# A hybrid decoder layer on one core: the samples' stage without large GpSimd instructions, a merging stage that opens on half of its products, and two last stages joined into one

## The edit

1. **Samples.** POOL keeps only four memsets: the keys' product for the first dilation and the diagonal of delta are DVE's. The bias rows move behind the spreading of q, are all copied by ACT, and reach the heads' layout straight from SBUF (`head_rows`), not through HBM; their store to HBM moves behind the loads. SP's loads stand in another order, and each dilation's keys have a semaphore. PE's state products stand ahead of the turning of the key sums. The softmax, the values' products and the picking stand ahead of the spreading of delta and the 32 updates, which are last; the values' copies go by quarters. The states are stored head by head.
2. **Merging.** PE opens with the first four parts (the heads) of products 0 to 3, turns 0 to 2 standing between them, then adds the other four parts. POOL's program alternates `split_w(j)` and `scale(j)` for j below 5. The first heads are loaded right behind the first weights and are split first.
3. **Down projection and embedding gate** are one function with one block. The gate's tiles lie over tiles of the down projection that are no longer read. In the last block of the down projection SP loads p, `w_ple_proj`, x and two tiles of `w_ple_gate`, and the engines split them; PE goes from its last product to the projection of p, and the mean of the last block stands behind two of these.

```diff
 samples, POOL
-            pool.wait_ge(q_copied, NSAMP)
-            pool.wait_ge(keys_loaded, 16 * NV)
-            times_q(pool, 0).then_inc(first_times_q, 1)
-            pool.wait_ge(delta_done, 1)
-            pool.tensor_tensor(diag[:, :, :], ident[:, :]...broadcast_to([P, HB, P]), along(delta[:, :], P), ALU.mult).then_inc(diag_done, 1)
 samples, DVE
-            widen_bias(dve)
-            copy_bias_even(dve)
             dve.wait_ge(new_loaded, 48)
...
+            for i, n in enumerate((1, 2, 0)):
+                kv = keys[0:KEYS[n], n, :]
+                dve.wait_ge(keys_loaded[n], 16)
+                dve.tensor_tensor(kv, kv, qrow[0:KEYS[n], :], ALU.mult).then_inc(keys_times_q, 1)
+                dve.wait_ge(keys_times_q, i + 1)
                 dve.tensor_reduce(cols[0:KEYS[n], n, :], ..., AX_X, ALU.add).then_inc(cols_done, 1)
 merging, PE
-            for i in tiles(0):
-                turn(i)
+            for j in range(MIX_BANKS - 1):
+                products(0, j, 0, HEADS)
+                if j < 3:
+                    if j == 0:
+                        pe.wait_ge(const_loaded, 32)
+                    turn(j)
+            products(0, 0, HEADS)
+            products(0, 1, HEADS)
+            products(0, MIX_BANKS - 1, 0, HEADS)
+            for j in range(2, KD):
+                if j in (2, 4, 6):
+                    turn(3 + (j - 2) // 2)
+                if j < MIX_BANKS:
+                    products(0, j, HEADS)
+                else:
+                    products(0, j)
 joined stage, SP, last block of the down projection
+                    if j == 1 and not more:
+                        sp.wait_ge(a_lo_done, NB * KH)
+                        load_p(0)
+                        load_wp()
+                        load_gx(0, 0)
+                    if j == 5 and not more:
+                        load_wg(0)
+                        load_wg(1)
 joined stage, PE
-            mean(NB - 1)
+                for j in range(LEAD):
+                    project(b, j, first)
+                if first:
+                    mean(LAST)
```

More of the change, by code:

```diff
@@ L1273, in store @@
         for v in range(NV):
-            for copies in copied:
-                sp.wait_ge(copies, 2 * v + 2)
+            sp.wait_ge(copied, 4 * v + 4)
             dst = t["bias_flat"][v].rearrange("(q r) -> q r", r=ROWS + 1)[:, 0:ROWS]
@@ L1295, in pair_sums, with copy @@
         return ps[:, 4 + 2 * (n % 2):6 + 2 * (n % 2), 0:384]
[L1297 to L1303, removed]
+    def copy(act):
+        for n in range(4 * NV):
             act.wait_ge(summed, n + 1)
-            act.activation(pair(n), pair_sums(n), ACT.Copy).then_inc(copied[1], 1)
+            act.activation(pair(n), pair_sums(n), ACT.Copy).then_inc(copied, 1)
     def sum_rows(pe):
@@ L1315, in sum_rows, with head_rows @@
             m.then_inc(summed, 1)
-        for copies in copied:
-            pe.wait_ge(copies, 2 * NV)
-    return load, store, finish, widen, copy_even, copy_odd, sum_rows
+        pe.wait_ge(copied, 4 * NV)
+    def head_rows(sp, into, first, last, signal):
+        sp.wait_ge(copied, 4 * NV)
+        for h in range(AH):
+            sp.dma_start(into[h:NBH:AH, :, :], rows[h:NBH:AH, :, h, first:last]).then_inc(signal, 16)
+    return load, store, finish, widen, copy, sum_rows, head_rows
 HB = HEADS * NSAMP
@@ L1542, in _ @@
             pe.matmul(ps[:, 1, 0:HB], ones[:, :], kq_prod[:, :], start=True, stop=True).then_inc(dots, 1)
+            pe.wait_ge(state_loaded, 16 * HEADS)
+            pe.wait_ge(rows_copied, 1)
+            for c in range(HB):
+                m = pe.matmul(ps[:, 2, 2 * c:2 * c + 2], state[:, c, :], kq[:, c, :], start=True, stop=True)
+            m.then_inc(kqs_done, 1)
             for i, n in enumerate((1, 2, 0)):
@@ L2012, in mean, with products @@
                 pe.matmul(mean_ps[:, 0:width(b)], ones_mean[:, :], acc[:, 0:width(b)], start=True, stop=True).then_inc(means_done, 1)
-            def products(b, j):
+            def products(b, j, first=0, last=KD):
                 n = b * KD + j
-                if b == 0:
+                if b == 0 and first == 0:
                     pe.wait_ge(w_lo_done, j + 1)
@@ L2019, in products @@
                     pe.wait_ge(bank_read, n - MIX_BANKS + 1)
-                for k in range(KD):
+                for k in range(first, last):
                     if j == 0 and k == 0:
@@ L2130, in merge_and_weigh @@
                 weigh(i + 1)
+            low_heads()
             weigh(0)
@@ L2625, in block_work @@
                         evacuate(b, j - 1)
+                    if j == KD - 3 and last:
+                        split_p(0)
+                        split_wp()
                     if j == KD - 1:
```

785 lines of the change are left out of this document (390 added, 395 removed).

## The computation

```python
h = rmsnorm(x, g_pre_mix); proj = h @ w_in            # q,k,v of the delta rule | gate z | beta, decay | q,k,v of the attention
o_dn = rmsnorm(gated_delta(silu(conv(qkv_dn)), beta, g), g_dn_out) * silu(z)      # 4 heads of 128
o_at = merge_by_denominator(attention over (128,1), (512,4), (2048,16))           # 8 heads of 64, window and dilation
x = x + rmsnorm(concat(o_dn, o_at) @ w_out, g_post_mix)
gt, up = split(rmsnorm(x, g_pre_ffn) @ w_gate_up)
x = x + rmsnorm((silu(gt) * up) @ w_down, g_post_ffn)                             # 2816 hidden columns
x = x + rmsnorm(sigmoid(x @ w_ple_gate) * (p @ w_ple_proj), g_ple)                # embedding gate
# samples, delta rule, per head:   s = s*exp(g);  delta = (v - k@s)*beta;  s = s + outer(k, delta);  o = q @ s
# samples, attention: scores of q with gathered cached keys + bias row, softmax, times gathered cached values
```

## Where the time went without the edit

| | us |
|---|---|
| median of 3 runs | 3841.65 (3839.93 to 3842.64) |
| the profiled execution | 3840.81 |
| its span, first to last instruction | 3839.0 |
| PE busy in the span | 3418.6 (89%) |
| DVE, ACT, POOL busy | 1667.2, 1198.5, 840.7 |

### Profiler output for the unedited kernel

One profiled execution on the slowest core, in us unless ns is written; L12 is line 12 of the kernel. 1 busy time (PEld: TensorE's weight loads), 2 busy tenths in 40 slices (PEclk: granted clock), 3 DMA queues, 4 the chain that ended last, 5 costly groups with the idle time before them and its releaser, 6 DMA issues. The chain is left out here.

```text
span 3839.0 us, 61619 instructions
## 1 busy us (share of the span) xinstructions
PE 3418.6 (89%) x24762; PEld 3234.8 (84%) x24762; DVE 1667.2 (43%) x2263; ACT 1198.5 (31%) x2487; POOL 840.7 (22%) x460
## 2 busy tenths in 40 slices
PE   7999999647888888884979999999999799999697
PEld 6899999426777677774978999999999799999697
DVE  6553122445656666665856122111121333443465
ACT  4111122215655555552325001111100244432332
POOL 3111111011111211124313111111111245554132
PEclk9999999768989999996999999999999899999898
DMA  3223344542333233325342333411111255553321
GB/s 111 73 67 88 111 180 158 184 124 75 92 92 81 69 94 91 89 60 172 121 147 105 127 127 127 146 39 39 39 42 44 97 172 189 202 204 125 121 80 70
DMA packets 278812, 420.05 MB, mean 109 GB/s; under 512 B 65022, under 2 KB 222398, under 8 KB 268432
## 3 DMA queue, kind: packets, MB, share of 16 engines
q1 hardware_dynamic: 278616, 417.30, 34.2%
HBM read 292.65 MB, written 158.13 MB: 117 GB/s over the span
## 5 line engine op out<-in xcount | busy, mean ns | idle before, releaser
L78 PE MATMUL pd_prod<-pd_h_hi,pd_whi 128*128 128x412 f32 x1760 | 616.3, 350 | 25.9 <-DVE pd_h_lo L2420 25.9
L79 PE MATMUL pd_prod<-pd_h_hi,pd_wlo 128*128 128x412 f32 x1760 | 616.3, 350 | 0.0
L80 PE MATMUL pd_prod<-pd_h_lo,pd_whi 128*128 128x412 f32 x1760 | 616.2, 350 | 0.0
L78 PE MATMUL pa_proj<-pa_h_hi,pa_whi 128*128 128x412 f32 x1160 | 407.5, 351 | 32.9 <-DVE pa_h_lo L408 24.2
L79 PE MATMUL pa_proj<-pa_h_hi,pa_wlo 128*128 128x412 f32 x1160 | 407.3, 351 | 0.0
L80 PE MATMUL pa_proj<-pa_h_lo,pa_whi 128*128 128x412 f32 x1160 | 406.0, 350 | 0.0
L78 PEld LDWEIGHTS pd_prod<-pd_h_hi,pd_whi 128*128 128x128 f32 x1760 | 331.3, 188 | 29.2 <-issue 25.6
L79 PEld LDWEIGHTS pd_prod<-pd_h_hi,pd_wlo 128*128 128x128 f32 x1760 | 331.4, 188 | 3.0 <-issue 0.8
L80 PEld LDWEIGHTS pd_prod<-pd_h_lo,pd_whi 128*128 128x128 f32 x1760 | 331.1, 188 | 1.4
L78 PE MATMUL pe_prod<-pe_ahi,pe_whi 128*128 128x412 f32 x880 | 311.4, 354 | 23.3 <-DVE pe_alo L2681 21.8
L2579 POOL TENSOR_TENSOR pe_wlo<-pe_w,pe_whi 128x1408 fp32r<-128x1408 f32 x80 | 264.5, 3317 | 235.5 <-ACT pe_whi L2590 235.5
(11 more groups left out here) (377 smaller groups left out, 6494.7 us busy)
## 6 DMA issues: line engine op xcount, KB each, us to landing
pe_w<-in_w_down SPq DMA_DIRECT2D x80, 704.0 KB, 4.0
scratch_at<-pa_work SPq DMA_DIRECT2D x24, 1024.0 KB, 5.6
pb_qkv<-scratch_at SPq DMA_DIRECT2D x32, 768.0 KB, 5.2
pd_w<-in_w_gate_up SPq DMA_DIRECT2D x44, 512.0 KB, 5.6
out_new_cache_k<-in_cache_k SPq DMA_DIRECT2D x8, 2046.0 KB, 9.8
out_new_cache_v<-in_cache_v SPq DMA_DIRECT2D x8, 2046.0 KB, 15.5
pa_w<-in_w_in SPq DMA_DIRECT2D x29, 512.0 KB, 5.7
scratch_a<-pd_act SPq DMA_DIRECT2D x16, 824.0 KB, 3.8
```

Source lines behind the costliest of these rows:

```text
L78: pe.matmul(out, w_hi, a_hi, start=first, stop=False)
L79: pe.matmul(out, w_lo, a_hi, start=False, stop=False)
L80: return pe.matmul(out, w_hi, a_lo, start=False, stop=last)
```

## Expected

PE, busy 89% of the span, was taken as the bound except in the samples' stage and the last junction, with merging's opening also examined. Gains of 33 + 0 + 31 = 64 us gave 3777 us, range 3765 to 3788.

## Measured

| | before | changed |
|---|---|---|
| median, us | 3842.14 (4 runs, 3839.93 to 3844.31) | 3779.19 (4 runs, 3777.65 to 3781.91) |
| span of the profiled execution, us | 3839.0 | 3777.0 |
| PE busy | 3418.6 (89%) | 3423.3 (91%) |

The account below looks back on a forecast made before the run.

Parts of the forecast that it names:

- the junction: Between down projection and embedding gate: most of PE's 33.2 us pause goes, gain 31 us, ends 27 and 35.
- the samples': Samples' stage: its chain of single steps gets shorter, gain 33 us, ends 26 and 38.
- the merging term: Merging stage: PE starts 18 us sooner but block 0 ends as before, 0 us, ends 3 lost and 9 gained.
- Both stretches of the sum: Samples' stage: up to the state products' end, 25.1 us gained; from there to the stage's end, 49.4 us becomes 41.5.
- The stated upper end: Samples' stage: gain of 38 us if the clock stays high through the state products.
- The rival of the late transfers: Samples' stage: states, values or bias pieces land late, state products start 8 to 10 us later; 3786 us, chance 0.15.
- A round of 7.3 us: Merging opening: each POOL round of a tile and a low part takes 7.3 us, five of them from 1763.5.
- The wider bound: Merging stage: lower end of the term, 3 us lost if POOL's round takes 8 us.
- The sign that I had set for a failure of this term: Merging stage: the forecast is wrong if the stage is shorter by more than 5 us.
- the rival that gave it a gain: Merging stage keeps its lead: POOL's low parts fit DVE's gaps, block 0 ends 8 us sooner; 3769 us, chance 0.2.
- That PE's gap of over 10 us would be released by POOL: Merging stage: expected sign, a PE gap of over 10 us ahead of tile 5's turn, released by POOL.
- the rival on the clock: Gate: unbroken PE work is answered by a grant of 1.2 instead of 2.4 GHz; up to 4008 us, chance 0.02.

Follow-up runs that it names:

- the kernels with one part alone: Kernel before with only the samples' stage, only the merging function, or only the last two stages as changed: 3805.0, 3849.3 and 3810.8 us.
- e_heads_x: Changed kernel with two merging-stage loads swapped, the heads of block 1 ahead of x, both still behind the last weights: 3783.1 us, ratio 0.9833.
- the kernel with the join alone: Kernel before with only the last two stages (down projection and embedding gate) as changed: 3810.8 us, ratio 0.9919.
- e_pool_on: Changed kernel with the samples' first keys product and delta's diagonal given back to POOL, in the new order: 3783.1 us, ratio 0.9853.

## Afterwards

### Why the prediction was right, and where not

**The sum** was right (64 forecast, 62 measured), partly by luck: the junction held, but the samples' and the merging term missed by 6 us each in the two traces, in opposite directions. By the kernels with one part alone it is 38 for 33, a loss of 7 for 0, and 31 for 31.

**Samples: mechanism right, size off.** The chain was as described, and each point up to the state products came sooner than its forecast, by 1.6 to 2.7 us counted from the stage's start. Both stretches of the sum were mis-sized: up to the end of the state products 27.6 us were gained for 25.1, behind it 11.7 for 7.9. "The 13.65 us of state products ... end at 767.5": that is 59.5 us into the stage, measured 56.8, since they waited for nothing and the last bias copy was done at 750.3, not 752. "To the end ... I get 41.5 us": measured 37.7 (765.6 to 803.3). The picking takes 4.57 us, not 6.05, and the 1 to 2 us for a large last store do not exist: the next stage starts 4.6 us after the last update ends, the same step as before. The stated upper end (38, if the clock stays high) was 1 us short of this pair of traces, with a clock that rose only from 0.63 to 0.68; the averages (36.9) stay below it. The rival of the late transfers did not come true here (no bracket), and its milder form in the three later profiles costs at most 2 us.

**Merging: the right question, a wrong answer.** I had named the chain: sixth low part, `load_w(7)`, heads, tile 5, block 0's end. Two of its terms were too short. "A round of 7.3 us, five of them from 1763.5", which is 9.7 us into the stage: POOL's first low part in fact starts 5.3 us into it, and rounds from the third on last 7.3 to 7.4 us (1739.81, 1747.13, 1754.50, 1761.91), but the two before took 11.7 and 9.0 (1719.08 to 1730.79 to 1739.81): DVE waited for the first two tiles' transfers and ACT for the third weights'. That is 6 us more in the rounds and 4.4 less ahead of them, and `load_w(7)` came 50.5 us into the stage instead of 48.5. And "the heads of block 1 then are on ACT at about 1812.3 (fewer tiles are in the queue ahead)", which is 10 us from the issue of the last weights, took 14.2: in the queue ahead of them stands x, which was half of their own 13.2 us (`e_heads_x`). Behind them all six pieces of two tiles were issued at once (6.7 us, against 12.8 before); that these slowed them is likely but not shown. 2.0 and 4.2 us are the 6.2 us by which block 0 ended late. The wider bound was written down (3 us lost) but only for the rounds; the transfer had none. The sign that I had set for a failure of this term (a gain of over 5 us) was on the wrong side, and the rival that gave it a gain (0.2) fell too. That PE's gap of over 10 us would be released by POOL was nearly right (POOL's sum ended 0.6 us before DVE's low part, which released it) but too shallow: both stood behind ACT, and ACT waited for a transfer.

**Junction: right.** 31 forecast, 31 by the kernel with the join alone, 30.1 by the averages of the profiles. The waits were 1.25 us (1.1 forecast) and 2.34 us (3.0), and the grant of 0.99 in the gate leaves nothing of the rival on the clock. That the loads in the last down block cost nothing cannot be told from 1 us; PE waited for no weights in the gate's first block.

**The rule on the ports.** Rows 3, 4 and 8 had agreed with it, and `e_pool_on` puts it to a test: beside POOL's product a DVE product with two SBUF inputs took 9.98 us for 4.41, and it ended 4.3 us after POOL's; DVE's sum with one input, running beside the same POOL product for 3.2 us, took its 4.42 us. The Trainium skill (SBUF — State Buffer, section on SBUF's two separate sides) limits the lock to DVE operations with two SBUF inputs (against a GpSimd operation that reads SBUF) or in a fast mode that uses both ports. The trace agrees for the product with two inputs and for the sum with one; the fast modes no run here shows.

### What to carry to other kernels

Opening a stage with another engine's work moves nothing as long as the same late chain closes it: follow the last product of the first block back to a transfer, through the queue of every engine on the way, and count what stands ahead of that transfer in megabytes and not in places. A bracket can name the last release rightly (here DVE's low part, 0.15 us before the turn) and still stand only at the end of such a chain. And where two engines hold each other up, look at what stands behind the held instruction: beside POOL's product of the keys DVE lost nothing in the end (52.4 us for 52.0), beside the diagonal a 32-wide sum in front of the probabilities cost 6 us. And before a difference between two traces is put down to an edit, a third trace is worth a look: the grant in the values' products was 0.89 without POOL and 0.71 with it, but 0.70 in another kernel without it.

### What the runs showed that I had not expected

- An instruction of 32 columns on DVE, held for 6.90 us beside POOL's diagonal, delayed the values' products by some 6 us.
- The values' products took 12.4 to 13.2 us in seven profiles of the same stage and 15.3 and 15.6 in two, where the grant was 0.72 and 0.70 instead of 0.84 to 0.90. In the case of 15.6 us PE had done the same ahead of them (2.5 us of work in 5.3, at 0.50).
- A 768 KB load took 13.2 us from issue to use behind a load of 1.5 MB and 6.7 us ahead of it, in a stretch that moves up to 360 GB/s.
- Stages with the same code vary by more than the medians suggest: 909.1 to 914.8 us for the delta rule over 14 profiles, 94.5 to 100.0 us for the changed samples' stage over nine. What varies in the delta rule stays open; in the samples' stage it is the products' clock and the transfer of the bias rows.
